# mLSTM keys and values by pairs of tiles, in seven block products each

### What is the reference?

```python
def _layer(x, ctx, ...):
    xn = _rms_norm(x, g_norm) * (1 + sc[:, None]) + sh[:, None]
    cn = _rms_norm(ctx, g_norm) * (1 + sc_c) + sh_c
    (au, av, az, bq, bk, bv, bz, cq, ck, cv, co, cz, cg) = _split_proj(xn @ w_in)
    ...
    ql, kl, vl = mheads(cq), mheads(ck), mheads(cv)      # 4 heads of 64 each
    li_f, lf_f, li_b, lf_b = gates(cg)                   # log_sigmoid on the forget gates
    ...
    h_lf, _ = _mlstm_scan(ql, kl, vl, li_f, lf_f, st_f, True)
    h_lb, _ = _mlstm_scan(flip(ql), flip(kl), flip(vl), flip(li_b), flip(lf_b), st_b, True)

def _mlstm_scan(q, k, v, log_i, log_f, state, emit_h):
    def step(carry, inp):                                # chunks of 128 tokens
        kf = kc.astype(jnp.float32) * (D ** -0.5)
        b = jnp.cumsum(lf, axis=1)
        w_end = b[:, -1][:, None] - b + li
        m_new = jnp.maximum(b[:, -1] + m, jnp.max(w_end, axis=1))
        wk = jnp.exp(w_end - m_new[:, None])
        C_new = decay[..., None, None] * C + jnp.einsum('blh,blhd,blhe->bhde', wk, vf, kf)
        ...
```

### What was edited?

Keys and values of two neighbouring tiles are computed together. The two tiles, the two halves of the inputs and the two halves of the columns (keys, values) form a 2 by 2 by 2 block product, which is done in seven products instead of eight, each of 128 tokens by 512 inputs by 256 columns. Sums of rows are made by GpSimd, sums of weights and of products by VectorE, two copies by ScalarE. VectorE's gate chain is cut into steps, and the sums of the products are placed among them. Columns, state increments and gate rows get new places among the products, and the gate rows use one bank in place of two. The scale 0.125 moves from the keys to the queries. Three loads (weights of the next stage, two small ones in layer 1) are issued behind the last product.

```diff
@@ class Blocks
+    def order(self, late_fifth=False):
         yield 0, 1
         for n in range(len(self.sets)):
+            for i in (6, 2, 5, 7, 4) if n or late_fifth else (5, 2, 6, 4, 7):
                 yield n, i
             if n + 1 < len(self.sets):
                 yield n + 1, 1
             yield n, 3
...
@@ the stage's constants
+        ML_PAIRS = [0] + list(range(NT // 2 - 1, NC_T // 2 - 1, -1))
+        COLS_AT = 3
+        ROW_AFTER = [6, 2, 5, 7]
+        INC_AFTER = {(3, 3): range(0, 4), (4, 5): range(4, 8), (4, 4): range(8, 10), (4, 3): range(10, 11)}
...
@@ def pe_ml
-            e.wait_ge(*w_ready(("in", l, 4)))
-            for p, t in enumerate(ML4):
-                if p >= 2:
-                    e.wait_ge(*acop.of("mlv", l, ML4[p - 2]))
-                mm(e, P[p % 2], [(xnT[:, k, tile(t)], w4[:, k, :]) for k in range(8)]).then_inc(*proj.by("ml4", l, t))
-                if p:
-                    pe_ml_keys(e, l, p - 1)
-                else:
+            f, last = ml_blocks(l), len(ML_PAIRS) - 1
+            for n, i in f.order(True):
+                if (n, i) == (COLS_AT, 4):
+                    e.wait_ge(*aexp.of("cols", l))
+                pe_block(e, f, n, i)
+                if (n, i) == (0, 1):
                     pe_ml_gates(e, l, NT - 1)
-                if p == COLS_AT:
+                if n and i == 2:
+                    pe_ml_key(e, l, n - 1)
+                if (n, i) == (COLS_AT, 6):
                     pe_gate_cols(e, l)
-                for q in INC_AT.get(p, ()):
+                if n == last and i in ROW_AFTER and ROW_AFTER.index(i) < 2 * len(gates_of(l)):
+                    pe_gate_row(e, l, *divmod(ROW_AFTER.index(i), 2))
+                for q in INC_AFTER.get((n, i), ()) if i != 3 or n < last else ():
                     pe_inc(e, l, q)
...
@@ def a_ml
+            f, last = ml_blocks(l), len(ML_PAIRS) - 1
+            a_block_first(e, f, 0)
+            for n in range(last + 1):
+                a_block_corner(e, f, n)
+                if n == 0:
                     e.wait_ge(*vsta.of("lf", l))
                     ao.seq(e, e.activation(B, LF, ACT.Abs))
                     ao.seq(e, e.activation(B, B, ACT.Exp, scale=-1.0))
                     e.activation(B, B, ACT.Ln, bias=1.0).then_inc(*aexp.by("soft", l))
                 else:
+                    a_ml_key(e, l, n - 1)
+                if n == last:
+                    for m in range(len(gates_of(l))):
+                        a_gate_rows(e, l, m)
+                if n < last:
+                    if n == COLS_AT:
+                        a_gate_cols(e, l)
+                    a_block_first(e, f, n + 1)
...
@@ def v_ml
+            f, w4 = ml_blocks(l), ("in", l, 4)
+            weights = v_weight_sums(e, w4, weight(w4, 512), f.sets[0][3], None)
             for t in range(NT):
                 e.wait_ge(*turned.of("mlq", l, t))
                 e.tensor_copy(qT2[:, :, tile(t)], P[4 + t % 2][:, 0:256].rearrange("p (g t) -> p g t", g=2)
                               ).then_inc(*vcop.by("mlq", l, t))
-            v_gate_rows(e, l)
-            v_gate_ends(e, l)
+                if t in (4, 5, 6, 7):
+                    next(weights, None)
+            chain = itertools.chain(v_gate_rows(e, l), v_gate_ends(e, l))
+            sums = v_blocks(e, f, range(len(f.sets)))
+            for _ in range(3):
+                for gap in (3, 4, 1, 2, 4):
+                    for _ in range(gap):
+                        next(chain, None)
+                    next(sums)
+            for _ in chain:
+                pass
             v_gate_diag(e, l, 0)
-            for p in sorted(INC_AT):
-                for q in INC_AT[p]:
-                    v_inc(e, l, q)
...
+            for _ in range(5):
+                next(sums)
+            for q in INC_AFTER[3, 3]:
+                v_inc(e, l, q)
+            next(sums)
...
@@ def v_gate_rows (v_gate_ends is cut in the same way, in four steps)
             vo.seq(e, e.tensor_scalar(LI, LI, gb[:, 1:2], None, ALU.add))
+            yield
             e.wait_ge(*aexp.of("soft", l))
             vo.seq(e, e.scalar_tensor_tensor(LF, LF, 0.0, B, ALU.min, ALU.subtract))
+            yield
...
                 for c in range(NT):
                     ins = e.tensor_tensor_scan(view(B_, 128 * c, 128 * c + 128), ones[r, 0:128],
                                                view(LILF[:, 1, :], 128 * c, 128 * c + 128), 0.0, ALU.mult, ALU.add)
-                vo.seq(e, ins)
+                    if c == NT - 1:
+                        done = vo.did(ins)
+                    elif c % 3 == 2:
+                        yield
...
+                    yield
+                e.wait_ge(*done)
             vo.seq(e, e.tensor_tensor(Wd, LI, B, ALU.subtract))
+            yield
             e.tensor_tensor(NM, B, M, ALU.subtract).then_inc(*vsta.by("nm", l))
+            yield
...
@@ def g_ml: row sums of the next pair, among ones and increments
+            g_row_sums(e, f, ML_PAIRS[0], None)
+            for n in range(last + 1):
+                new = g_row_units(e, f, ML_PAIRS[n + 1], n) if n < last else iter(())
...
@@ def sp_ml
-                load_w(e, ("gla", 0), I["w_gla"][0], 512, proj.of("ml6", 1, NT - 1))
-            else:
-                load_w(e, ("in", l + 1, 0), I["w_in"][0][l + 1], 512, proj.of("ml6", l, NT - 1))
...
+            load_w(e, ("out", l, 1), I["w_out"][l][1], 512, part.of(("ml", l), len(ML_PAIRS) - 1, 3))
+            e.wait_ge(*bsum.of(("ml", l), len(ML_PAIRS) - 1, 12))
+            e.wait_ge(*bsum.of(("ml", l), len(ML_PAIRS) - 1, 21))
+            if l == DEPTH - 1:
                 e.dma_start(bz, I["lr_b"]).then_inc(*stage_in.by("bz"))
                 sp_wlr(e, 0)
+                load_w(e, ("gla", 0), I["w_gla"][0], 512)
+            else:
+                load_w(e, ("in", l + 1, 0), I["w_in"][0][l + 1], 512)
```

More of the change, by code:

```diff
@@ L160, in __init__, with shown @@
         self.rows, self.sums, self.first, self.dst = rows, sums, first, dst
-    def order(self):
+    def shown(self, q, ap):
+        return ap
+    def order(self, late_fifth=False):
         yield 0, 1
         for n in range(len(self.sets)):
-            for i in (6, 2, 5, 7, 4) if n else (5, 2, 6, 4, 7):
+            for i in (6, 2, 5, 7, 4) if n or late_fifth else (5, 2, 6, 4, 7):
                 yield n, i
@@ L169, in order, with shown @@
             yield n, 3
+class KeyBlocks(Blocks):
+    def shown(self, q, ap):
+        return ap.rearrange("p (a b) -> p a b", a=2) if q % 10 == 1 else ap.rearrange("p (h d) -> p h d", h=4)
 def staggered(units):
@@ L310, in program, with bank_of @@
         wsum = signal("v_weight_sums")
+        def bank_of(f, b):
+            return P[f.banks[b]][:, 0:f.cols]
         def pe_block(e, f, n, i):
@@ L350, in pe_block @@
             for k in range(4):
-                ins = e.matmul(P[f.banks[b]][:, 0:c], left[:, k, :], right[:, k, :], start=(k == 0 and i in (1, 4, 5, 6)),
+                ins = e.matmul(bank_of(f, b), left[:, k, :], right[:, k, :], start=(k == 0 and i in (1, 4, 5, 6)),
                                stop=(k == 3), skip_group_check=(i in (2, 3, 7)))
@@ L363, in a_block_first @@
                 e.wait_ge(*bsum.of(f.key, n - 1, 21))
-            e.activation(f.temps[0], P[f.banks[0]][:, 0:f.cols], ACT.Copy).then_inc(*bcop.by(f.key, n, 1))
+            e.activation(f.temps[0], bank_of(f, 0), ACT.Copy).then_inc(*bcop.by(f.key, n, 1))
         def a_block_corner(e, f, n):
             e.wait_ge(*part.of(f.key, n, 2))
-            e.activation(f.dst(e, n, 11), P[f.banks[0]][:, 0:f.cols], ACT.Copy).then_inc(*bcop.by(f.key, n, 11))
+            e.activation(f.dst(e, n, 11), f.shown(11, bank_of(f, 0)), ACT.Copy).then_inc(*bcop.by(f.key, n, 11))
         def v_blocks(e, f, ns):
@@ L372, in v_blocks @@
             c1, u2, u3 = f.temps
-            Yb, Zb, Wb = [P[b][:, 0:c] for b in f.banks[1:]]
+            Yb, Zb, Wb = [bank_of(f, b) for b in (1, 2, 3)]
             for n in ns:
@@ L384, in v_blocks @@
                 e.wait_ge(*bsum.of(f.key, n, "u3"))
-                e.tensor_tensor(f.dst(e, n, 22), Zb, u3, ALU.add).then_inc(*bsum.by(f.key, n, 22))
+                e.tensor_tensor(f.dst(e, n, 22), f.shown(22, Zb), f.shown(22, u3), ALU.add).then_inc(*bsum.by(f.key, n, 22))
                 yield
                 e.wait_ge(*part.of(f.key, n, 4))
-                e.tensor_tensor(f.dst(e, n, 21), Wb, u3, ALU.add).then_inc(*bsum.by(f.key, n, 21))
+                e.tensor_tensor(f.dst(e, n, 21), f.shown(21, Wb), f.shown(21, u3), ALU.add).then_inc(*bsum.by(f.key, n, 21))
                 yield
                 e.wait_ge(*part.of(f.key, n, 3))
-                e.tensor_tensor(f.dst(e, n, 12), Zb, u2, ALU.add).then_inc(*bsum.by(f.key, n, 12))
+                e.tensor_tensor(f.dst(e, n, 12), f.shown(12, Zb), f.shown(12, u2), ALU.add).then_inc(*bsum.by(f.key, n, 12))
                 yield
@@ L1640, in program @@
         chunk_end = al.at
```

(155 more changed lines are left out.)

22 lines of the change are left out of this document (6 added, 16 removed).

### Where does the old version spend its time?

One profiled execution on the slowest core, in us unless ns is written; L12 is line 12 of the kernel. 1 busy time (PEld: TensorE's weight loads), 2 busy tenths in 40 slices (PEclk: granted clock), 3 DMA queues, 4 the chain that ended last, 5 costly groups with the idle time before them and its releaser, 6 DMA issues.

```text
span 3893.9 us, 51478 instructions
## 1 busy us (share of the span) xinstructions
PE 3696.6 (95%) x18568; PEld 2590.5 (67%) x18568; DVE 2136.4 (55%) x4141; ACT 1420.1 (36%) x3393; POOL 1167.3 (30%) x1212
## 2 busy tenths in 40 slices
PE   7999899999999999999999999999999999969995
PEld 4888466655788656655677776788888788833331
DVE  4877667345588666445365464444444444464445
ACT  3434556123233555224344443431333322221213
POOL 2255000033126000033043344455444355113331
PEclk9999999999999999999999999999999999979998
DMA  5001310022101232122101001102101211059997
GB/s 209 29 1 46 127 56 23 31 76 82 68 29 44 87 111 96 38 78 71 50 27 43 21 28 72 44 31 91 35 23 43 113 44 35 31 234 365 369 356 294
DMA packets 90871, 355.46 MB, mean 91 GB/s; under 512 B 21224, under 2 KB 53488, under 8 KB 71808
## 3 DMA queue, kind: packets, MB, share of 16 engines
q1 hardware_dynamic: 72192, 313.33, 21.5%
q0 software_dynamic: 18432, 38.85, 2.7%
HBM read 405.50 MB, written 42.02 MB: 115 GB/s over the span
## 4 chain that ended last, share of the span: by engine, by line
PE 75%; DVE 5%; issue 4%; ACT 2%; POOL 2%; DMA 1%; DVEq 0%; PEldq 0%; SPq 0%; PEld 0%; POOLq 0%; ACTq 0%
PE psum L351 20%; PE psum L96 8%; PE psum L90 8%; PE psum L2190 6%; PE psum L4401 6%; PE psum L1486 4%; PE psum L1515 4%; PE psum L4423 3%; PE psum L2908 2%; PE psum L2659 2%; PE psum L2663 2%; PE psum L2683 1%; PE psum L2865 1%; PE psum L509 1%; PE psum L2027 1%
## 5 line engine op out<-in xcount | busy, mean ns | idle before, releaser
L351 PE MATMUL psum<-arena 128*128 128x256 f32 x5264 | 1170.3, 381 | 23.4 <-ACT arena L364 8.3
L351 PEld LDWEIGHTS psum<-arena 128*128 128x128 f32 x5264 | 995.3, 191 | 169.9 <-issue 19.5
L96 PEld LDWEIGHTS psum<-arena 128*128 128x128 f32 (+1 forms) x2948 | 331.6, 142 | 201.3 <-issue 120.5
L96 PE MATMUL psum<-arena 128*128 128x128 f32 (+1 forms) x2948 | 427.7, 280 | 34.4 <-ACT arena L2997 6.0
L90 PE MATMUL psum<-arena 128*128 128x256 f32 (+3 forms) x1408 | 426.8, 457 | 7.3 <-DVEq L223 5.7
L90 PEld LDWEIGHTS psum<-arena 128*128 128x128 f32 x1408 | 263.0, 191 | 138.7 <-issue 90.4
L2190 PE MATMUL psum<-arena 128*128 128x512 f32 x576 | 260.7, 601 | 0.9 <-ACT arena L2314 0.9
L4401 PE MATMUL psum<-arena 128*64 x512 | 229.5, 602 | 4.9 <-issue 3.1
L4402 PE MATMUL psum<-arena 128*64 128x512 f32 x512 | 229.6, 602 | 0.0
L218 DVE SCALAR_TENSOR_TENSOR arena<-arena 128x256 f32<-128x256 f32 (+1 forms) x164 | 131.5, 807 | 135.1 <-ACT arena L215 134.7
L431 POOL TENSOR_TENSOR arena<-arena 128x512 f32<-128x512 f32 x75 | 102.3, 1363 | 333.6 <-PE psum L351 257.1
(11 more groups left out here) (431 smaller groups left out, 6245.8 us busy)
## 6 DMA issues: line engine op xcount, KB each, us to landing
arena<-w_gu SPq DMA_DIRECT2D x32, 2048.0 KB
arena<-w_ada SPq DMA_DIRECT2D x24, 2048.0 KB
arena<-w_dn SPq DMA_DIRECT2D x32, 1024.0 KB
arena<-w_in SPq DMA_DIRECT2D x12, 2048.0 KB
arena<-w_out SPq DMA_DIRECT2D x6, 2048.0 KB
arena<-gate_rows_scratch SPq DMA_DIRECT2D x36, 256.0 KB, 3.4
x_scratch<-arena SPq DMA_DIRECT2D x18, 512.0 KB, 2.8
arena<-x SPq DMA_DIRECT2D x16, 512.0 KB, 10.1
```

The costliest lines, as they stand in the source:

```text
L96: ins = e.transpose(o, i, idn)
L351: ins = e.matmul(P[f.banks[b]][:, 0:c], left[:, k, :], right[:, k, :], start=(k == 0 and i in (1, 4, 5, 6)), stop=(k == 3), skip_group_che ...
```

### How long did it take before?

| | before |
|---|---|
| median of the runs | 3888.07 us |
| span of the profiled execution | 3893.9 us |
| TensorE busy, whole span | 3696.6 us (95%) |
| VectorE busy, whole span | 2136.4 us (55%) |
| first product of keys and values, layer 0 | at 732.88 us |
| a tile's key and value products | 7.03 us |
| end of VectorE's gate chain, layer 0 | at 769.44 us |
| first scores of the mLSTM, layer 0 | at 820.62 us |

### Did it help?

New time over old: 1.0082, so slower.

The changed kernel takes 3922.52 us (median of 5 runs, 3918.91 to 3924.86) against 3888.07 us before (median of 3): slower by a ratio of 1.0082, 95% interval 1.0071 to 1.0093. The profiled execution spans 3918.8 us, 24.9 us more than the one before.

What follows compares the result with a forecast made beforehand. TensorE was taken to bound the stage. Per layer 14 idle + 1.5 gate row - 7 saved = about 8.5 us slower, 17 for both, plus 1 for the clock: 3906 us, between 3886 and 3922; slower 0.72.

Steps and rivals of the forecast that it cites:

- the seven products: Key and value products of the mLSTM stage: 12.7 us a pair against 14.1, saving 1.4 us a pair, 7 a layer.
- the first wait: First pair, before the seventh product: TensorE stands about 6 us for the first VectorE sum, behind softplus, scans and subtraction.
- The next three waits: First two pairs: TensorE stands again, 2 to 4 us each, at the next three sums it needs.
- the end of the chain with seven sums in it: VectorE's gate chain with seven sums among its steps ends some 37 us after the first product starts.
- The clock: Idle stretches of TensorE may lower the granted clock: 1 us added to the 17 for both layers.
- the late start: First two pairs: TensorE idles 14 us a layer, having 23 us of work before the gate chain ends at 37.
- The wait for the gate row's copy: A gate row waits for the copy out of its bank, adding about 1 to 2 us a layer.
- The loads moved behind: Loads issued behind the last product are wanted over 100 us later and cost nothing.
- Two rivals: From follow-up runs: the softplus wait itself costs (about 3907 us); slow products add up fully, 6.5 us a layer (3909 us).

### Why was the prediction right in direction and short in size?

The main cause of the slowdown, 34 us by the medians: the new products need VectorE's sums at once, and in VectorE's list these stand among and behind the steps of the gate chain, so that TensorE, which sets the end here, stands idle in four stretches of 5.6, 0.6, 4.3 and 1.2 us in the first two pairs and comes out of them at a lowered clock. With nothing changed but the places of the sums in that list the kernel took 3897.5 us in place of 3922.5, so the order alone is worth 25 us. No run placed the remaining 9 us.

Point by point:

- That the seven products save about 7 us a layer in themselves was right. They run at 0.218 us an instruction, 61.0 us for five pairs, against 68.7 us for ten tiles at 6.87 us from the first instruction to the turn behind it: 7.7 us.
- That TensorE waits for sums behind the chain was right, and so was where it begins: the softplus was forecast to end 10 us after the first product and ended at 9.96, and the first wait was forecast as about 6 us and took 5.6.
- The next three waits were forecast at 2 to 4 us each and took 0.6, 4.3 and 1.2. The sum of idle is smaller than said because the products between the waits ran at a lowered clock (24 instructions in 7.16 us in place of 5.4) and filled time that would have been idle. With the waits filled by multiplications that nobody reads, the 24 took 5.4 us and the same three stretches were 3.0, 4.5 and 5.1 us; some 2 us of the last came from longer steps of VectorE.
- The loss that counts is how late the second pair's seventh product starts: 36.0 us after the first one, where 11 products and two turns at full clock need 20.1. That is 15.9 us a layer; the forecast said 14, and came that near partly by luck. It took the end of the chain with seven sums in it, 37 us, less 12 products, 23 us of work. In the trace TensorE waits for the sixth sum, which stands two steps ahead of the chain's end (39.3 us), and 11 products lie ahead of it. And steps of the chain were longer than the forecast took them from the kernel before: three scans took 1.63 us and one 1.24, beside a row sum of GpSimd, where others of that shape took 1.04 and 0.41. The forecast gave this no price.
- The clock was mis-sized too. The forecast put 1 us for both layers. Behind the last wait 48 instructions lasted 12.85 us and not 10.53, 2.3 us in each layer. So this term missed 3.6 us, about as much as the late start, with 3.8. With the waits filled the clock stayed at 1.00 in layer 1 and these 48 lasted 10.6 us; in layer 0 they still lasted 12.3.
- The wait for the gate row's copy was forecast at 1 to 2 us and took 1.2.
- The loads moved behind cost nothing that the trace shows, as forecast: from the first stage's start to 2300 us no wait of TensorE ends with a transfer. No run put them back.

Together, 15.9 + 2.3 + 1.2 - 7.7 = 11.7 us in layer 0, and the stage measured 11.9 us longer there and 11.3 in layer 1. The forecast had 8.5 and 8.5. So in place of 17 us forecast, 18 with the clock, 23.2 came in the stage.

The other missing part lies outside it. The medians differ by 34.5 us, the two profiled runs by 24.9, of which 23.2 are the two stages; the profiled run of the kernel before took 3895.79 us, 7.7 us above its median. So some 11 us of the medians' difference are not placed by these two traces, and the measured 3922.5 us stands half a microsecond above the forecast's upper end of 3922. In 20 later runs the kernel before took 3882 to 3899 us, with medians 2 and 3 us above 3888.07, so a part of the 11 us is its own scatter.

How such scatter can arise is seen in the run with the sums dealt out evenly. Its two stages are within 1 us of the kernel before (0.7 and 0.2 us longer), and yet its profiled run is 6.7 us longer. Of these, 5.7 lie between the two stages, where TensorE does the same work in both kernels. The rows show that stretch for the kernel before, for the kernel after and for the run with the sums dealt out evenly:

```profile
820.62:1620.64 800.02, 777.13 (x4346) 543.33 (x4347) 504.32 (x1000) 330.00 (x720) 173.96 (x197) 0.99 0.20 71
```

```profile
830.75:1632.21 801.46, 777.51 (x4347) 544.44 (x4347) 510.04 (x1004) 329.87 (x718) 179.07 (x202) 0.99 0.21 74
```

```profile
821.50:1627.21 805.71, 783.64 (x4346) 548.76 (x4347) 509.29 (x1004) 329.82 (x718) 179.12 (x202) 0.98 0.21 74
```

With as many instructions TensorE is busy 6.5 us longer than in the kernel before, at a clock of 0.98 in place of 0.99, and idle 0.8 us less. The kernel after has the same work there and is only 1.4 us longer, so the 5.7 us are not put down to the change. Why the clock falls in one run and not in the others was not tried and stays open.

Two rivals fell. Moving only the first sum ahead of the softplus left the kernel at 3925.5 us: the wait of 5.6 us went away and one of 8.2 us came up three products later, ending at the same moment. So not one wait but the work ahead of the sums costs. Filling the waits to hold up the clock left it at 3919.2 us: the products in the first two pairs ran at full clock and the last of the awaited sums came no earlier (38.5 us after the first product, against 36.0), while VectorE's list had no gap up to it. So the slow products ahead of it are hidden behind VectorE's list, and only those behind it cost.

### What carries over to other kernels?

A product form that needs another engine's sums between its steps turns that engine's list into part of the critical path, however idle the engine is on average; count what stands ahead of each sum in its list, and set the work that nobody awaits soon behind them, not ahead. Moving one wait only moves the idle time when the same work still stands ahead of the next one: compare the moment at which the last needed result arrives, not the longest wait. And add the clock behind a wait to the price of the wait.

### What did the runs show of the hardware that was not expected?

- Very short VectorE operations took about five times as long beside a GpSimd sum: a copy of 4 by 128 elements 1.20 us for 0.22, an addition of one number to as many 1.28 for 0.27, in two kernels with the same VectorE code there. Six scans took 5.01 us beside three such sums and 1.99 us without. GpSimd's sum was longer too in many of these meetings, 1.66 to 2.5 us for 1.27. That each delays the other is read from these coincidences; no run took the sums away. The Trainium skill, page "GPSIMD Engine Reference", section 8 on key points, says that GpSimd shares its SBUF interfaces with VectorE and that they contend when a VectorE instruction reads two SBUF inputs or is in a mode that uses two ports; the trace agrees for the scans, which read two inputs, and whether the copy and the addition used two ports it does not show. Each meeting above cost about 1 us.
- A higher granted clock brought nothing ahead of a sum that another engine set: with a clock of 1.00 over layer 1's stage that sum came 38.5 us after the first product, with 0.91 at 36.0, as VectorE's steps ran longer. Behind it the higher clock gave 2.3 us back. The stage took 98.12 us with the waits filled and 97.91 without.
